# Row maximum ahead of the late copies, head readiness without the V tiles, and three early weight tiles outside the ring

## The edit

The three tiles of `ckv` and `kpe` of the first stage get places of their own, 12 KB at an offset of 42 KB in the scratch area. POOL issues their loads right behind the one of tile 24, without waiting for a slot; every later tile has a number lower by three in the ring. Their copies to HBM are issued at ring tiles 34, 36 and 38, where they were issued right behind the loads before. ACT waits for those copies before it writes the scratch area there. In the attention, `headk` is counted up to the last q or k part only and not to the V part; on DVE the V copies that use bank 4 and the halo copies move from ahead of the row maximum to behind it.

```diff
+        def early_v(s):
+            return vw(SCR + (42 + 4 * s) * KB, BF16, 2048)
...
+        ADA_EARLY = 24
+        EARLY_W = (("win", 0, 0, WBLK["ckv"]), ("win", 0, 0, WBLK["ckv"] + 1), ("kpe", 0, 0))
...
             def early_part(q):
                 for b, (name, c, th) in enumerate(EARLY):
                     key = (0, 0, name, c, th)
-                    n = wt(win_key(0, 0, name, c))
-                    wv = wslot(n).rearrange("p (k m) -> p k m", k=16)
+                    s = EARLY_W.index(win_key(0, 0, name, c))
+                    wv = early_v(s).rearrange("p (k m) -> p k m", k=16)
                     if q == 0:
+                        pe.wait_ge(d_early[s], "w")
...
                     if q == 3:
                         ins.then_inc(*pe_tile.up(key))
-                        w_last[n] = (pe_tile, key)
...
             ada(0, ADA_FIRST[6], (0,))
-            for name, c, th in EARLY:
-                place(win_key(0, 0, name, c))
...
+            def early_load(s):
+                pool.h.dma_start(out=early_v(s), in_=weight_source(EARLY_W[s])[0]).then_inc(*d_early[s].up("w", 16))
+
+            def early_copy_out(s):
+                wkey = EARLY_W[s]
+                what = (0, (wkey[0],) + wkey[3:])
+                place[what] = sum(1 for q in place if q[0] == 0)
+                early[what] = s
+                pool.wait_ge(d_early[s], "w")
+                pool.h.dma_start(out=wcopy[0][place[what]], in_=early_v(s)).then_inc(*d_ecopy[s].up("c", 16))
...
                 pool.h.dma_start(out=wslot(n)[:, 0:size], in_=src).then_inc(*w_in_slot[n % NW].up(wkey, 16))
-                while behind < n - (8 if n < 38 else 5) + 1:
+                if n == ADA_EARLY:
+                    for s in range(3):
+                        early_load(s)
+                if 34 <= n < 40 and n % 2 == 0:
+                    early_copy_out((n - 34) // 2)
+                while behind < n - (8 if n < 35 else 5) + 1:
                     copy_out(behind)
                     behind += 1
...
                 elif kind == "kT":
                     m = min(512, GS[g].LK - at)
                     evict(kTn_v(g, h, at, at + m), key, n=m)
+                else:
+                    return
                 act_tile.at[(l, g, "headk", h)] = act_tile.n
...
                 ga_units(l, g, 0, f0)
+                if not prev:
+                    for s in range(3):
+                        act.wait_ge(d_ecopy[s], "c")
...
-                    if th == gs.NH - 1:
+
+                def halo_tokens(name, c, th):
+                    if name == "glua" and th == gs.NH - 1:
                         if gs.GEN:
...
+                def late_part(kind, bank):
+                    return gs.GEN and kind == "V" and bank == 4
+
                 def dense(i):
                     e0, e1 = d_units(gs, i)
                     e2 = e1 if gs.GEN else e0 + 1
                     for e in range(e0, e2):
                         tokens(*d_unit(gs, e))
+                        if not gs.GEN:
+                            halo_tokens(*d_unit(gs, e))
                     h, parts = head_parts(gs, i)
                     for kind, at_, bank in parts:
-                        head(l, g, h, kind, at_)
+                        if not late_part(kind, bank):
+                            head(l, g, h, kind, at_)
...
+                def after_maximum(i):
+                    if not gs.GEN:
+                        return
+                    h, parts = head_parts(gs, i)
+                    for kind, at_, bank in parts:
+                        if late_part(kind, bank):
+                            head(l, g, h, kind, at_)
+                    for e in range(*d_units(gs, i)):
+                        halo_tokens(*d_unit(gs, e))
...
                         d.tensor_reduce(out=smax[:, s0:s0 + gs.R], in_=src, axis=AX.X, op=ALU.max, negate=True).then_inc(*dve_tile.up((l, g, "mx", i)))
+                    if 1 <= i <= n_it:
+                        after_maximum(i - 1)
```

More of the change, by code:

```diff
@@ L164, in build_program @@
         d_side = [S(f"d_side{i}") for i in range(6)]
+        d_early = [S(f"d_early{i}") for i in range(3)]
+        d_ecopy = [S(f"d_ecopy{i}") for i in range(3)]
         w_cast = S("w_cast")
@@ L918, in pool_program @@
         def pool_program():
-            place, came = {}, {}
+            place, came, early = {}, {}, {}
             seen = behind = last = 0
+            def early_load(s):
[7 more added lines that the diff above has]
+                pool.h.dma_start(out=wcopy[0][place[what]], in_=early_v(s)).then_inc(*d_ecopy[s].up("c", 16))
             def kept(wkey):
@@ L947, in pool_program @@
                     what = (wkey[1], (wkey[0],) + wkey[3:])
-                    pool.wait_ge(w_copied[came[what] % NW], worder[came[what]])
+                    if what in early:
+                        pool.wait_ge(d_ecopy[early[what]], "c")
+                    else:
+                        pool.wait_ge(w_copied[came[what] % NW], worder[came[what]])
                     src = wcopy[wkey[1]][place[what]][:, 0:size]
@@ L2045, in build_program @@
         sigs = [pe_tile, act_tile, dve_tile, d_rope, d_invc, d_last, w_cast] + w_in_slot + w_copied + d_const + d_x + d_mask + d_cache + d_kvo
-        sigs += d_us + d_u + d_yn + d_rb + d_res + d_yo + d_nx + d_fx + d_fy + d_side
+        sigs += d_us + d_u + d_yn + d_rb + d_res + d_yo + d_nx + d_fx + d_fy + d_side + d_early + d_ecopy
         build_program.plan = {q.name: q.at for q in sigs}
```

## The program it belongs to

```python
for l in range(2):                       # two layers, for two groups of tokens (g=0: 1024 tokens, g=1: 512)
    shift, scale, gate = split(silu(cond) @ w_ada[l] + b_ada[l], 3)       # the "ada" weight tiles
    h = rms_norm(x, norm_w[l]) * (1 + scale) + shift
    q_a, kv_a, g_a, ..., glu_in, g_d, merge_logits = split(h @ w_in[l])   # "ckv", "kpe", "qa", "ga", "glua", "glub", "gd", "mg"
    ...
    kv_up = kv_all[..., :KV_LORA] @ w_kvb                                 # k ("kT") and v ("V") of 8 heads
    s = einsum('bqhd,bkhd->bhqk', q, k) * scale
    p = softmax(s)                                                        # row maximum, exp, row sum, scale
    y_a = einsum('bhqk,bkhd->bqhd', p, v) * silu(g_a)
    u = glu_in[..., :W] * sigmoid(glu_in[..., W:])                        # feeds a depthwise conv over positions
    ...
    x = x + gate * (merged @ w_out[l])
```

## The kernel as it stood

| what | before |
|---|---|
| time, median of 3 runs | 4893.55 us (4891.53 to 4994.66) |
| profiled execution, its own time | 4892.7 us |
| its span, slowest of 8 cores | 4891.7 us (4882.9 to 4891.7) |
| PE busy | 4747.2 us, 97% of the span |
| PE on the chain that ended last | 94% |
| PE waits for ada tiles | 86.7 us in 26 waits, 86.1 us of it in the first 250 us |
| DMA share, 80 to 117 / 117 to 148 / 148 to 158.5 us | 1.03 / 0.94 / 0.11 |
| PE waits from 630 us to 2400 us | 1.7 us in three waits |
| granted TensorE clock over the span | 0.991 |

### One profiled run, no edit

One profiled execution on the slowest core, in us unless ns is written; L12 is line 12 of the kernel. 1 busy time (PEld: TensorE's weight loads), 2 busy tenths in 40 slices (PEclk: granted clock), 3 DMA queues, 4 the chain that ended last, 5 costly groups with the idle time before them and its releaser, 6 DMA issues.

```text
span 4891.7 us, 68644 instructions; the slowest of 8 cores (4882.9 to 4891.7 us)
## 1 busy us (share of the span) xinstructions
PE 4747.2 (97%) x25020; PEld 2281.9 (47%) x25020; DVE 2090.1 (43%) x3430; ACT 1215.5 (25%) x2049; POOL 738.4 (15%) x1398
## 2 busy tenths in 40 slices
PE   2899999999999999999999999999999999999998
PEld 1355554444444445544444555544444444554445
DVE  4256656542222233653234665645222224365324
ACT  2245522111111123222113553221111112322111
POOL 1111111111111111111111011111111110111110
PEclk7999999999999999999999999999999999999999
DMA  9957779788888876676595443887777777546865
GB/s 198 180 116 149 137 153 196 170 167 182 184 173 193 187 217 168 183 210 190 151 240 129 107 101 84 170 187 162 162 161 159 157 151 219 151 153 196 245 196 139
DMA packets 326777, 828.29 MB, mean 169 GB/s; under 512 B 97944, under 2 KB 111384, under 8 KB 326192
## 3 DMA queue, kind: packets, MB, share of 16 engines
q0 software_dynamic: 192288, 693.98, 63.2%
q1 hardware_dynamic: 134160, 129.91, 8.8%
HBM read 856.80 MB, written 259.78 MB: 228 GB/s over the span
## 4 chain that ended last, share of the span: by engine, by line
PE 94%; DMA 3%; DVE 1%; issue 1%; ACT 1%; SPq 0%; POOL 0%; DVEq 0%; ACTq 0%; POOLq 0%
PE psum L495 45%; PE psum L508 26%; PE psum L692 9%; PE psum L844 6%; DMA arena<-w_ada 2%; PE psum L645 2%; PE psum L646 1%; PE psum L655 1%; PE psum L744 1%; PE psum L871 1%; DMA arena<-w_in 1%; DVE smax L1475 1%; DMA arena<-x 0%; PE psum L541 0%; PE psum L551 0%
## 5 line engine op out<-in xcount | busy, mean ns | idle before, releaser
L495 PE MATMUL psum<-arena 128*128 128x512 bf16 (+1 forms) x10656 | 2253.0, 371 | 0.8 <-DVE ssum L1490 0.8
L495 PEld LDWEIGHTS psum<-arena 128*128 128x128 bf16 x10656 | 1023.8, 98 | 1207.1 <-issue 11.3
L508 PE MATMUL psum<-arena 128*128 128x512 bf16 x5952 | 1303.4, 380 | 6.4 <-DMA arena<-w_in 6.4
L1273 DVE TENSOR_TENSOR arena<-psum,arena 128x512 f32<-128x512 f32 (+1 forms) x564 | 389.2, 691 | 1642.8 <-PE psum L495 1419.6
L975 ACT ACTIVATE arena<-psum 128x512 f32<-128x512 f32 (+2 forms) x832 | 483.9, 591 | 2169.4 <-PE psum L495 1555.5
L508 PEld LDWEIGHTS psum<-arena 128*128 128x128 bf16 x5952 | 580.5, 98 | 700.5 <-issue 17.7
L1273 DVE TENSOR_TENSOR arena<-arena 128x512 f32<-128x512 f32 (+8 forms) x1022 | 652.2, 654 | 171.7 <-DMA arena<-x 49.1
L692 PE MATMUL psum<-arena 128*128 128x512 bf16 x2304 | 523.1, 379 | 0.0
L952 POOL DMA_DIRECT2D arena<-wcopy x406 | 214.9, 530 | 1214.9 <-PE psum L495 605.6
L952 POOL DMA_DIRECT2D arena<-w_in x300 | 160.3, 534 | 1520.7 <-PE psum L495 735.6
L692 PEld LDWEIGHTS psum<-arena 128*128 128x128 bf16 x2304 | 218.9, 98 | 234.7
(11 more groups left out here) (99 smaller groups left out, 2004.5 us busy)
## 6 DMA issues: line engine op xcount, KB each, us to landing
wcopy<-arena POOLq DMA_DIRECT2D x366, 512.0 KB, 12.5
arena<-wcopy POOLq DMA_DIRECT2D x366, 512.0 KB, 4.8
arena<-w_in POOLq DMA_DIRECT2D x300, 512.0 KB, 11.2
arena<-w_ada POOLq DMA_DIRECT2D x96, 512.0 KB, 15.5
arena<-w_bproj POOLq DMA_DIRECT2D x64, 512.0 KB, 8.4
arena<-scr SPq DMA_DIRECT2D x128, 256.0 KB, 8.7
arena<-w_out POOLq DMA_DIRECT2D x48, 512.0 KB, 10.7
arena<-x SPq DMA_DIRECT2D x80, 256.0 KB, 12.6
```

The source lines that it names most:

```text
L495: ins = t.matmul(out, lhsT=a, rhs=b, start=(i == 0), stop=(i == len(pairs) - 1))
L508: ins = t.matmul(bk(b), lhsT=wv[:, k, :], rhs=hT_v(g, k, *sl(th)), start=(k == 0), stop=(k == 15))
L1273: d.tensor_tensor(out=out, in0=x, in1=y, op=op).then_inc(*dve_tile.up(key))
```

## A guess before measuring

The prediction took the kernel as bound by TensorE, with only its own waits to be won. It summed 6.4 + 3 + 13 = 22 us, so 4893.5 - 22 = 4871 us, range 4858 to 4885 us.

## Measured

About level: a run takes 0.42% less time than it did.

The ratio of after to before is 0.9958 (95% interval 0.9943 to 0.9972), which is about 4873 us beside 4893 us. The plain median of the nine executions after the change, 4937.49 us, holds executions at a lower granted clock; the ratio leaves them out on both sides. The profiled execution took 4873.31 us.

What follows compares the result with a forecast made beforehand.

Steps and rivals of the forecast that it cites:

- the first `qa` wait: Start: TensorE stands 6.43 us before the first `qa` matmul; with its load asked for earlier, the whole 6.4 us goes.
- the ada tiles: Start: early tiles' copies to HBM leave the stream ahead of the last ada tiles; 3 of 7.3 us of waits go.
- the attention: Attention: waits of the scores for tanh and exp go, 8.6 + 5.8 us, less 1 us that reappears: 13 us.
- around 110 us: Start: when the first `qa` load is asked for, instead of 158.49 us; it should have landed by 155 us.
- the wait for the tanh: Attention, 14 new heads: scores wait for ACT's tanh only because the V part's count asks for it; 8.6 us go.
- the wait for the exp: Attention: with the row maximum ahead of the V copy, 16 of 18 waits go, 5.8 of 8.4 us.
- less 1 us for waits that reappear at the transposes: Attention: deduction of 1 us from the gains of 8.6 + 5.8 us for waits coming back at the transposes.
- The other side: Attention: late V copies hold bank 4, costing 20 us; start gives back only 6; about 4907 us, no own chance given.

## Review

### Why the prediction held, and which of its terms were mis-sized

The main cause of the measured 19.5 us (mean of the cores' spans; ratio 0.9958) is that TensorE, the engine that sets the time, lost waits in two places and no work: 8.1 us before the first attention and 11.4 us behind it. With only the three early weight tiles moved out of the ring, the first attention began 8.6 us earlier and the time from there to the end was unchanged within 0.5 us. With only the V part left out of the count that the scores of a new head wait for, 5.4 us went behind that point; with only the row maximum put ahead of the late copies on VectorE, 8.2 us. The prediction, 4871 us with 22 us of gain (6.4 for the first `qa` wait, 3 for the ada tiles, 13 for the attention), agrees with about 4873 us, and it named both places and what is waited for in them. That the sums are so close is in part luck: 6.4 + 3 = 9.4 us stood for a measured 4.8 + 1.3 + 2.0 = 8.1 us, and 13 us for 11.4 us, in the start a gain that was missing covered two terms that were too large, and in the attention two gains taken too small covered a loss taken too small. The terms came out as follows.

- **The wait before the first `qa` matmul, 6.4 us: gone, but smaller on the mean.** The term was read on the slowest core, which had the longest of these waits; the eight cores waited 2.86 to 6.43 us, 4.96 us on the mean, and none waits after the change. The load is issued at 109.75 us instead of 158.49 us, as forecast ("around 110 us"), because the ring is no longer held by the three early tiles. From the last ada matmuls to the first `qa` matmul TensorE took 165.35 - 146.4 = 19.0 us before and 159.25 - 145.1 = 14.2 us after, 4.8 us less on the mean of the cores. Holding back that load, and with it those behind it, brought a wait of 7.72 us back (slowest core), and the first scores 7.5 us later (mean).
- **The ada tiles, 3 us: too much.** The last of them is used 1.3 us earlier on the mean of the cores. The prediction took the copies to HBM of the three early tiles as standing in the stream ahead of the last ada tiles. Only one of them did: before the change they were issued at 117.64, 121.18 and 159.01 us, 30 us and more behind their loads and not right behind them, and they landed at 145.28, 148.97 and 168.63 us, while the last two ada loads landed at 143.99 and 147.72 us (slowest core). After the change no copy lands ahead of the last ada load. The landing times agree: up to the third last ada load, at 138.4 us on the mean of the cores, both kernels are equal, and the last one lands at 146.2 us before and at 144.9 us after. With the `qa` loads and the copies all held back, these last loads came only another 0.6 us faster, so that 2.0 us can be shown for the whole and not 3.
- **A term that was missing: the clock, 2.0 us.** From the first `qa` matmul to the first scores it took 94.0 us before and 92.0 us after (means of the cores), with the same work. The views of the two stretches of 128 matmuls (start and end, length, busy us and instructions of PE, PEld, DVE, ACT, POOL, then granted clock, DMA share and GB/s) show it; before:

```profile
161.40:167.70 6.30, 0.00 (x0) 0.00 (x0) 5.25 (x7) 0.59 (x1) 0.00 (x0) 0.75 0.92 166
167.77:197.30 29.53, 29.53 (x129) 13.21 (x130) 9.63 (x14) 4.18 (x7) 9.01 (x17) 0.94 0.99 178
```

  and after:

```profile
153.00:160.80 7.80, 7.80 (x24) 2.90 (x23) 3.42 (x8) 3.96 (x7) 1.44 (x3) 0.63 1.01 217
160.88:188.60 27.72, 27.72 (x130) 12.71 (x129) 14.60 (x21) 4.77 (x8) 4.77 (x9) 1.00 1.04 242
```

  Before, TensorE stood still for 6.3 us while the granted clock was 0.75 on the mean, and began its next stretch partly at the lower level of 1.2 GHz (0.94 on the mean). After, it goes over without a break, and the whole stretch is at 2.4 GHz. The load held back brought the slower stretch back: 29.57 us instead of 27.79 us for the 128 matmuls. Not every such wait does this: in the kernel before, the core with the shortest one (2.86 us) had no slower stretch (granted clock 1.00, 27.7 us), while with only the new order on VectorE one core had 29.3 us behind a wait of 2.73 us. The Trainium skill, TensorE: Matmul & The Clock Gate, section What's actually happening, says that the throttled clock is the default and that activity releases it; by that rule the trace agrees, as the idle gap is followed by the slower stretch.
- **The attention, 8.6 + 5.8 - 1 = 13 us: the sum nearly right, the terms not.** In layer 1, where nothing else disturbs, the span from the first to the last scores fell from 351.4 to 345.4 us, and in layer 0 from 369.4 to 363.5 us, 11.9 us together. The parts in layer 1 are -5.4 us (the wait for the tanh), -3.8 us (the wait for the exp) and +3.2 us (new waits at the tail transposes, the last two transposes of an iteration); if layer 0 is counted like it, -10.9, -7.7 and +6.5 us. Both gains were larger than the prediction had them from the rows of waits, 8.6 and 5.8 us, and the part that comes back was 6.5 us, not 1 us. That "less 1 us for waits that reappear at the transposes" is the term that was most mis-sized, and the errors covered each other. Of the 18 waits for the exp 15 went and not 16, and in the last head of layer 1 it was two halo copies, not a V copy, that held the row maximum back (0.50 us).
- **Where the tanh's wait went.** The prediction took the wait for the tanh as one that only a count asked for. TensorE no longer waits for it there, but the bank that it wants next, bank 7, is still held by a V copy that stands on VectorE behind a product with the gate, and that product needs the same tanh. With the V copy put ahead of the product the waits (3.3 us by the profile in 14) were gone and layer 1 fell by 3.2 us more, to 342.2 us. With only the shorter count the same waits appear (3.0 us in 14), with only the new order on VectorE none do.
- **The other side: the moved V copies free bank 4 too late, and the kernel ends at 4907 us.** No such wait is in any of the profiles; with only the order on VectorE changed, no step of layer 1 became longer than before, so the moved copies cost nothing there.

The three parts by themselves give 8.6 + 5.4 + 8.2 = 22.2 us, the change 19.5 us. Of the 2.7 us between them 1.3 us lie in the attention, where the parts give 6.6 us in layer 0 and 6.5 us in layer 1 and the change 5.9 and 6.0 us, and 0.5 us in the start (8.6 against 8.1 us). The remaining 0.9 us is no more than what stretches without any edit differ by from kernel to kernel: from the last of the 64 iterations of layer 0 to the next scores it is 1217.3 to 1218.3 us, and the first scores of the kernels with an unchanged start lie between 258.05 and 259.35 us. It wasn't taken apart.

### What to carry to other kernels

A buffer that is held across a phase in a ring can block all the loads behind it: give it a place of its own, and count as gain the wait it caused, on the mean of the cores and not on the slowest alone, and the clock lost behind it. Before a transfer is counted as standing in the way of another, look up when each was issued and when it landed. When a wait on one signal is taken away, follow the next resource that the waiting engine claims back through its holders; if the same late event stands in that chain, part of the wait returns one step later; here a swap of two instructions on the other engine removed it. A trace's intervals between the same instruction of successive iterations settled such questions to about 0.1 us, where times of whole executions could not.

### What the runs showed of the hardware

In these traces a wait in front of a matmul cost more than the profile's idle time says. Timeline before, one boundary between heads:

```profile
306.74 0.39 PE L495 MATMUL psum<-arena 128*128 128x128 bf16 x4
...
307.74 0.38 PE L645 MATMUL psum<-arena 128*128 128x512 bf16 x1 [0.62 <-ACT arena L975]
307.95 0.38 PE L646 MATMUL psum<-arena 128*128 128x512 bf16 x1
```

A matmul of 512 columns is drawn 0.38 us long, but the next begins 0.21 to 0.22 us after it: back to back they overlap by about 0.16 us. The idle time of 0.62 us is counted from the drawn end, so that overlap is lost as well and the wait costs about 0.78 us. Seven such waits are 4.3 us in the row of layer 1 and 7 x 0.78 = 5.5 us by this count; taking them away gave 5.45 us. For the exp, 2.7 us by the row plus 7 x 0.16 us is 3.8 us; the trace gave 3.83 us. The waits of the tail transposes fit less well: with only the shorter count, 1.5 us in seven plus 7 x 0.16 us is 2.6 us, and the steps grew by 2.74 us; with the whole change, 1.8 us in seven gives 2.9 us, and they grew by 3.23 us. The Trainium skill, Perfetto Trace Analysis, section Tensor Engine Instruction, says that the end of a TensorE instruction is an estimate of the profiler and no measurement; the overlap of 0.16 us in this trace agrees.
